# Reordering loads, waits and first blocks in a bidirectional encoder layer: ring loads before decay loads, a folded-key wait at its reader, the first up and gate blocks in 384 and 128 tokens

## The diff under test

Six edits. (1) At a tile's end the loads of the next tile's first two weights (fzf, gr) are issued before the queue waits for the end of the down projection and loads the tile's stored queries, which the decays use. (2) PE takes up M0 and M1 after the output projection, where they are read, not before it. (3) The first two up and gate blocks are done for 384 tokens, then the last 128 tokens are transposed and done. (4) In pass 1 the transposes of the keys move behind the next tile's fz projection, on PE and ACT. (5) In pass 2 ACT takes the logarithms of the forget gate before the Silu of gr, and DVE does the rotary steps between the decays. (6) At the start the loads of the constants are split and put behind those of x, and some of GpSimd's fills of memory and the waits for them are moved behind the first norms.

```diff
@@ pe_program, pass 1 @@
+    def k_tr(s):
+        ps = begin(DENSE, "kT", s)[:, :].bitcast(BF16)
+        for i in range(4):
+            pe.wait_ge(*M.at("krope", s, i))
+            ins = pe.transpose(ps[:, i * 128:(i + 1) * 128], M.qtok[:, s % 2, i * 128:(i + 1) * 128], M.identb[:])
+        ins.then_inc(M.full("kT", s), 1)
...
         if s:
+            k_tr(s - 1)
             kt_tr(s - 1)
             chunk_in(s - 1, 0)
...
-        ps = begin(DENSE, "kT", s)[:, :].bitcast(BF16)
-        for i in range(4):
-            pe.wait_ge(*M.at("krope", s, i))
-            ins = pe.transpose(ps[:, i * 128:(i + 1) * 128], M.qtok[:, s % 2, i * 128:(i + 1) * 128], M.identb[:])
-        ins.then_inc(M.full("kT", s), 1)
@@ pe_program, pass 2 @@
-        m0, M0 = weights("M0")
-        m1, M1 = weights("M1")
...
         tr(("n2", t, 1), ALL8)
+        m0, M0 = weights("M0")
+        m1, M1 = weights("M1")
+        mem_w = (M0, M1)
         mem_s(0)
...
-        for b in range(1, 4):
-            tr(("n3", t, b), ALL8)
+        tr(("n3", t, 1), ALL8)
+        tr(("n3", t, 2), ALL8)
+        normed("n3", t, 3)
+        n, wt = weights("up0")
+        ps = [begin(ALL8, part, t, i) for i in range(2) for part in ("g", "u")]
+
+        def first_up(c0, c1, last):
+            for o in range(4):
+                for k in range(KC):
+                    w0 = ((o ^ 1) * KC + k) * 128
+                    ins = pe.matmul(ps[o][:, c0:c1], wt[:, w0:w0 + 128], nT[:, k, c0:c1], start=(k == 0), stop=(k == KC - 1))
+                if last:
+                    ins.then_inc(M.full(("g", "u")[o % 2], t, o // 2), 1)
+
+        first_up(0, 384, False)
+        tr(("n3", t, 3), ALL8)
         normed("n3", t)
-        for jj in range(JF // 2):
+        first_up(384, T, True)
+        left(n, "u", t, 1)
+        for jj in range(1, JF // 2):
@@ act_program, pass 1: the eviction of kT follows the next tile's tanh @@
         if s:
+            k_evict(s - 1)
             s16(s - 1, 0)
@@ act_program, pass 2 @@
-        for hd in range(4):
-            act.wait_ge(*M.full_at("gr", t, hd))
-            act.activation(X1[:, OG0 + hd, :], M.ps("gr", t, hd)[:, :], AF.Silu).then_inc(M.evicted("gr", t, hd), 1)
         if t == 0:
             act.wait_ge(*M.at("vo_st0"))
         for hd in range(4):
             log_f(q, hd)
+        for hd in range(4):
+            act.wait_ge(*M.full_at("gr", t, hd))
+            act.activation(X1[:, OG0 + hd, :], M.ps("gr", t, hd)[:, :], AF.Silu).then_inc(M.evicted("gr", t, hd), 1)
         exps(q)
@@ dve_program, pass 2 @@
-        for hd in range(4):
-            decayed(q, hd)
-        for b in range(4):
+        def q_rope(b):
...
+        rope_at = {1: (0,), 2: (1,), 3: (2, 3)}
+        for hd in range(4):
+            decayed(q, hd)
+            for b in rope_at.get(hd, ()):
+                q_rope(b)
@@ pool_program, start: the fills of onesV, carry, U and V follow the first norms @@
@@ sp_program @@
     sp.dma_start(out=M.H[:, 0, :], in_=x_rows(0, 0)).then_inc(M.landing("x_ld0", "x", 0), 16)
-    sp.dma_start(out=M.con[:], in_=M.con_d).then_inc(M.landing("con_ld"), 16)
     sp.dma_start(out=M.G[:, GMIX, :], in_=M.gain_d[GMIX:GMIX + 1, :].partition_broadcast(128)).then_inc(M.landing("gain_ld0"), 16)
+    sp.dma_start(out=M.con[:, ident], in_=M.con_d[:, ident]).then_inc(M.landing("ident_ld"), 16)
     for b in range(1, 4):
         sp.dma_start(out=M.H[:, b, :], in_=x_rows(0, b)).then_inc(M.landing(f"x_ld{b}", "x", 0), 16)
+    rest = CON_AT["ident"][0]
+    sp.dma_start(out=M.con[:, 0:rest], in_=M.con_d[:, 0:rest]).then_inc(M.landing("con_ld"), 16)
+    sp.dma_start(out=M.con[:, rest + 128:NCON], in_=M.con_d[:, rest + 128:NCON]).then_inc(M.landing("con_ld"), 16)
...
             sp.dma_start(out=M.PF[:, 0:4, :], in_=M.ob_d[t + 1]).then_inc(M.landing("ob_ld", t + 1), 16)
-            ring_to(b0 + np_)
+            ring_to(b0 + np_ + 2)
             sp.wait_ge(*M.at(f"sq_st{(NT - 2 - t) % 2}", NT - 2 - t))
             for b in range(4):
                 sp.wait_ge(*M.full_at("dn", t, 1, b))
             sp.dma_start(out=M.X1[:, 4:8, :], in_=M.sqs_d[t + 1]).then_inc(M.landing("sq_ld", t + 1), 16)
```

More of the change, by code:

```diff
@@ L522, in pe_program @@
     normed("nm", 0, 2)
+    k_tr(q)
     kt_tr(q)
@@ L681, in mem_s @@
             pe.wait_ge(*M.evicted_at("tr", "n2", t, b))
-            for hp, wt in ((0, M0), (1, M1)):
+            for hp, wt in enumerate(mem_w):
                 toks(lambda k: nT[:, k, b * 128:(b + 1) * 128], wt, 512, ALL8, ("ms", t, b, hp))
@@ L831, in x_square, with k_evict @@
         square(("n1", s, b), M.H[:, b, :])
-    act.wait_ge(*M.at("const"))
+    def k_evict(s):
+        act.wait_ge(*M.full_at("kT", s))
+        tok0 = (NT - 1 - s) * T
+        act.copy(M.KT[:, tok0:tok0 + T], M.ps("kT", s)[:, :].bitcast(BF16)[:, 0:512]).then_inc(M.evicted("kT", s), 1)
     for b in range(4):
         x_square(0, b)
+    act.wait_ge(*M.at("const"))
     act.wait_ge(*M.at("lb_d"))
@@ L901, in act_program @@
         exps(s)
-        act.wait_ge(*M.full_at("kT", s))
-        tok0 = (NT - 1 - s) * T
-        act.copy(M.KT[:, tok0:tok0 + T], M.ps("kT", s)[:, :].bitcast(BF16)[:, 0:512]).then_inc(M.evicted("kT", s), 1)
     q = NT - 1
@@ L908, in act_program @@
     VmT = M.P[:, 4:8, :].rearrange("p a t -> p (a t)")
+    k_evict(q)
     s16(q, 0)
@@ L1183, in rope @@
         return ins, t1, PF[:, 5, 256:256 + 16 * nh].rearrange("p (h c) -> p h c", c=16), dv[:, :, 0:16]
+    dve.wait_ge(*M.at("ident_ld"))
+    dve.tensor_copy(M.identb[:], M.cs("ident")).then_inc(M.event("identb"), 1)
+    dve.wait_ge(*M.at("gain_ld0"))
+    for b in range(4):
+        scaled(("n1", 0, b), M.H[:, b, :], M.G[:, GMIX, :])
     dve.wait_ge(*M.at("con_ld"))
-    dve.tensor_copy(M.identb[:], M.cs("ident")).then_inc(M.event("identb"), 1)
     dve.tensor_copy(M.bandb[:, 0, :], M.cs("band_prev"))
     dve.tensor_copy(M.bandb[:, 1, :], M.cs("band_next"))
-    dve.wait_ge(*M.at("gain_ld0"))
     dve.wait_ge(*M.at("const"))
-    for b in range(4):
-        scaled(("n1", 0, b), M.H[:, b, :], M.G[:, GMIX, :])
     dve.wait_ge(*M.at("par_ld"))
@@ L1286, in dve_program @@
                 dve.wait_ge(*M.at(f"gain_ld{i}"))
-        for hd in range(4):
-            scan(q, hd)
-        centre(q)
-        for hd in range(4):
-            decayed(q, hd)
-        for b in range(4):
+        def q_rope(b):
             dve.wait_ge(*M.full_at("qa", t, b))
@@ L1303, in dve_program @@
             dve.tensor_tensor(out, t1, t2, ALU.add).then_inc(M.event("qrope", t, b), 1)
+        for hd in range(4):
+            scan(q, hd)
+        centre(q)
+        rope_at = {1: (0,), 2: (1,), 3: (2, 3)}
+        for hd in range(4):
+            decayed(q, hd)
+            for b in rope_at.get(hd, ()):
+                q_rope(b)
         ktok_evict(q)
@@ L1503, in pool_program @@
     pool.memset(M.sm[:, 48:49], EPS)
[L1504 to L1508, removed]
+    pool.memset(M.sm[:, 49:50], -0.5).then_inc(M.event("half"), 1)
+    pool.wait_ge(*M.at("half"))
     for i, (name, L) in enumerate(P1_SLOTS):
@@ L1513, in pool_program @@
         rstd(("n1", 0, b))
+    pool.memset(M.onesV[:], 1.0 / 128)
+    pool.memset(M.carry[:], 0.0)
+    pool.memset(M.U[:], 0.0)
+    pool.memset(M.V[:], 1.0).then_inc(M.event("const"), 1)
     casts = 0
@@ L1574, in x_rows @@
         return M.x_d[r0:r0 + 128, :]
+    ident = slice(CON_AT["ident"][0], CON_AT["ident"][0] + 128)
     sp.dma_start(out=M.H[:, 0, :], in_=x_rows(0, 0)).then_inc(M.landing("x_ld0", "x", 0), 16)
-    sp.dma_start(out=M.con[:], in_=M.con_d).then_inc(M.landing("con_ld"), 16)
     sp.dma_start(out=M.G[:, GMIX, :], in_=M.gain_d[GMIX:GMIX + 1, :].partition_broadcast(128)).then_inc(M.landing("gain_ld0"), 16)
+    sp.dma_start(out=M.con[:, ident], in_=M.con_d[:, ident]).then_inc(M.landing("ident_ld"), 16)
     for b in range(1, 4):
         sp.dma_start(out=M.H[:, b, :], in_=x_rows(0, b)).then_inc(M.landing(f"x_ld{b}", "x", 0), 16)
+    rest = CON_AT["ident"][0]
+    sp.dma_start(out=M.con[:, 0:rest], in_=M.con_d[:, 0:rest]).then_inc(M.landing("con_ld"), 16)
+    sp.dma_start(out=M.con[:, rest + 128:NCON], in_=M.con_d[:, rest + 128:NCON]).then_inc(M.landing("con_ld"), 16)
     sp.dma_start(out=M.par[:], in_=M.par_d).then_inc(M.landing("par_ld"), 16)
```

## The computation

```python
n = rms_norm(h, norm_mix)                     # 1. token mixing
q_r, fz_f, fz_b, i_r, g_r, q_a, k_a, v_a, gate_r, gate_a = split(n @ w_in)
f = lb + (1 - lb) * sigmoid(fz)               # forget gates, log f, decays
o = gla_chunkwise(q, 1 - f_fwd, log f_fwd, i) + backward scan of the same
y_rec = (norm(o) * silu(g_r)) @ w_br_rec
y_att = window_gqa_sink(rope(q_a), rope(k_a), v_a) @ w_br_att
h = h + (sigmoid(gate_r) * y_rec + sigmoid(gate_a) * y_att) @ w_out
n = rms_norm(h, norm_mem)                     # 2. attention into 256 memory rows
p = softmax((n @ w_q) @ k_mem.T);  h = h + (p @ v_mem) @ w_o
n = rms_norm(h, norm_ffn)                     # 3. SwiGLU with a conv of width 3
u, g = split(n @ w_up);  h = h + (silu(conv3(g)) * u) @ w_down
out = rms_norm(h, final_norm)
```

## Baseline

| what | value |
|---|---|
| median of 3 runs | 3140.93 us |
| the profiled execution, its own time | 3136.43 us |
| its span on the slowest core (core 2) | 3134.9 us |
| spans of the 8 cores | 3115.2 to 3134.9 us |
| busy in the span: PE, DVE, ACT, POOL | 83%, 52%, 40%, 5% |
| granted TensorE clock, mean of core 2 | 0.873 of full speed |
| chain that ended last: PE, DVE, issue, DMA, ACT | 71%, 9%, 7%, 6%, 5% |

### Profiler output for the unedited kernel

The page is one execution under the profiler, slowest core; times in us unless marked ns, Lnnn a source line. Parts: engine busy times, 40 slices in busy tenths (PEclk is TensorE's granted clock), DMA queues, the critical chain, the costliest instruction groups (busy, mean ns, idle before and its releaser), DMA issues.

```text
span 3134.9 us, 45693 instructions; the slowest of 8 cores (3115.2 to 3134.9 us)
## 1 busy us (share of the span) xinstructions
PE 2590.2 (83%) x13737; PEld 1263.9 (40%) x13960; DVE 1645.0 (52%) x3563; ACT 1262.8 (40%) x2182; POOL 159.1 (5%) x347
## 2 busy tenths in 40 slices
PE   3778788688968896979698979897889788987988
PEld 1344445334434443434343434343444344433443
DVE  1666665545545464546354735463646264626463
ACT  3556655434233433433243324332433243324331
POOL 1111010000000000000000000000000000000000
PEclk9888888789978898789878986999799969996999
DMA  8777878622442244134513351335133503450332
GB/s 184 144 157 156 165 154 156 205 95 108 155 161 84 106 159 171 56 120 146 196 41 135 131 211 41 133 133 211 35 134 139 212 22 127 148 187 25 138 135 89
DMA packets 68359, 415.74 MB, mean 133 GB/s; under 512 B 8071, under 2 KB 8071, under 8 KB 37020
## 3 DMA queue, kind: packets, MB, share of 16 engines
q1 hardware_dynamic: 59356, 355.11, 31.9%
q0 software_dynamic: 8768, 57.71, 10.8%
HBM read 407.48 MB, written 75.03 MB: 154 GB/s over the span
## 4 chain that ended last, share of the span: by engine, by line
PE 71%; DVE 9%; issue 7%; DMA 6%; ACT 5%; POOL 1%; DVEq 0%; SPq 0%; ACTq 0%; POOLq 0%
PE ps L405 39%; PE ps L412 10%; PE ps L750 10%; PE ps L602 2%; DMA sb_wring<-wscr 2%; PE ps L475 2%; PE ps L473 2%; DMA sb_wring<-mscr 2%; PE ps L617 1%; PE ps L460 1%; ACT sb_HG L800 1%; DMA sb_H<-x 1%; PE ps L420 1%; DVE sb_H L1377 1%; PE ps L449 1%
## 5 line engine op out<-in xcount | busy, mean ns | idle before, releaser
L405 PE MATMUL ps<-sb_nT,sb_wring 128*128 128x512 bf16 (+1 forms) x4873 | 1148.7, 394 | 110.5 <-DMA sb_wring<-wscr 72.1
L405 PEld LDWEIGHTS ps<-sb_nT,sb_wring 128*128 128x128 bf16 x4992 | 502.6, 102 | 726.6 <-issue 210.3
L784 ACT ACTIVATE sb_ntok<-sb_H 128x1024 bf16<-128x1024 f32 x130 | 137.5, 1058 | 538.4 <-DVE sb_H L1470 271.1
L750 PE MATMUL ps<-sb_wring,sb_X 128*128 128x512 bf16 x1376 | 304.4, 379 | 1.7
L1047 ACT ACTIVATE sb_PF<-ps,sb_par 128x512 f32<-128x512 f32 x176 | 136.8, 777 | 392.3 <-PE ps L405 389.9
L412 PE MATMUL ps<-sb_wring,sb_nT 128*128 128x512 bf16 (+1 forms) x1241 | 280.0, 378 | 7.6 <-ACT sb_nT L789 5.4
L1443 DVE SCALAR_TENSOR_TENSOR sb_PF<-ps,sb_par,sb_PF 128x511 f32<-128x511 f32 x176 | 131.9, 750 | 196.9 <-ACT sb_PF L1047 196.9
L750 PEld LDWEIGHTS ps<-sb_wring,sb_X 128*128 128x128 bf16 x1408 | 137.3, 98 | 167.2 <-issue 2.2
L1076 DVE SCALAR_TENSOR_TENSOR sb_ntok<-sb_H,sb_ss,sb_G 128x1024 bf16<-128x1024 f32 x96 | 123.0, 1282 | 153.1 <-POOL sb_ss L1495 142.9
L1085 DVE TENSOR_TENSOR_SCAN sb_HG<-sb_con,sb_HG 128x512 f32<-128x512 f32 x64 | 78.2, 1223 | 215.4 <-ACT sb_HG L800 215.3
L1493 POOL TENSOR_SCALAR sb_ss<-sb_ss 128x1 f32<-128x1 f32 x131 | 38.6, 295 | 2874.7 <-ACT sb_ntok L784 2874.6
(11 more groups left out here) (161 smaller groups left out, 3264.2 us busy)
## 6 DMA issues: line engine op xcount, KB each, us to landing
sb_wring<-wscr SPq DMA_DIRECT2D x160, 1024.0 KB, 5.0
sb_wring<-wscr SPq DMA_DIRECT2D x80, 768.0 KB, 5.5
sb_H<-x SPq DMA_DIRECT2D x64, 512.0 KB, 10.1
sb_wring<-mscr SPq DMA_DIRECT2D x32, 1024.0 KB, 5.5
wscr<-wall POOLq DMA_DIRECT2D x20, 1024.0 KB, 16.8
out<-sb_H POOLq DMA_DIRECT2D x32, 512.0 KB, 14.4
sb_wring<-wall POOLq DMA_DIRECT2D x11, 1024.0 KB, 12.2
ntscr<-sb_nT SPq DMA_DIRECT2D x8, 1024.0 KB, 14.9
```

The lines of the kernel that those rows point to most:

```text
L405: ins = pe.matmul(ps[:, 0:N], wt[:, o:o + 128], rhs(k), start=(k == 0), stop=(k == nk - 1))
L750: ins = pe.matmul(ps[b][:, :], X1[:, jf, b * 128:(b + 1) * 128], wt[:, (jf % 8) * 512:(jf % 8 + 1) * 512], start=(jf == 0), stop=(jf == JF ...
L784: act.activation(M.ntok[:, i % 2, :], src, AF.Square, scale=1.0 / 32, accum_out=M.ss[:, i % 8:i % 8 + 1]).then_inc(M.event("sq", *nid), 1)
```

## Timing with the edit

New time over old: 0.9349, so faster.

The changed kernel took 2932.98 us (median of 4 runs, 2930.43 to 2948.75), the kernel before 3140.93 us beside it (median of 3 runs; a fourth took 3175.14 us and is not in the ratio). The ratio, which goes by the means (2936.3 and 3140.8 us), is 0.9349 with a 95% interval of 0.9307 to 0.9391: 204 us less, between 191 and 218. Runs in which one half of the chip ran at a lower clock are left out of every ratio, which leaves one run of the kernel with the ring loads alone, a time without an interval; in its other four the slowest core of the half that kept its clock took 3063.6 to 3077.8 us.

The account below looks back on a forecast made before the run. TensorE was taken to bound the kernel, with 71% of the chain that ended last; waits removed, 61 + 34 + 36 + 24 + 32 = 187 us, gave 2954 us. The forecast was 2957 us, range 2920 to 3010.

Parts of the forecast that it names:

- load of the next tile's first weights: Tile boundaries: of 72.1 us in 8 waits for fzf weights, seven waits go, 61 us, and nothing is given back.
- folded keys waited for where they are read: Before the output projection: 56.1 us in 8 waits, last merge hidden behind; about 4.3 us a tile go, 34 us.
- start: Start of the kernel: its edits were counted as zero.
- the clock: TensorE: shorter idle may also keep its clock up; no size given.
- The rotary estimate: Pass 2 rotary wait, 119.6 us: earlier scans, but more activation table loads; 4.5 us a tile saved, 36 us.
- The up and gate term: Norm wait ahead of the transposes (55.3 us) and last eviction, partly filled by 384 tokens: 3 us a tile, 24 us.
- The pass 1 term: Key transposes, 46.1 us of waits: next fz still needs PSUM banks, so 4.5 us in seven tiles, 32 us.

Follow-up runs that it names:

- the ring loads alone: Kernel before with only the loads of the next tile's first two weights (fzf, gr) ahead of the wait for the down projection's end: 3068.85 us, one run.

## Looking back

### Why the prediction was right

The forecast was 2957 us (2920 to 3010), as a sum of waits taken out of TensorE's order: 187 us. Measured were 2933 us, a ratio of 0.9349 (0.9307 to 0.9391), 204 us less. The main cause of the measured outcome is that TensorE waits less, in four places of each tile of pass 2 and at the tile boundaries of pass 1; two waits for weights, which left almost whole, are about two thirds of it, together with the lower clock that each left behind. On each of the three cores with all matmul records TensorE's idle time fell by 153 us and its busy time by 40 to 50 us. The bytes are the same (415.7 and 415.8 MB); what changed is the order of the instructions. With the load of the next tile's first weights moved ahead of the end of the down projection alone, the kernel took 3068.85 us beside 3148.65 (one run; 70 us less on core 2); with the wait for the folded keys moved to their reader alone, its ratio was 0.9807 (61 us). In TensorE's waits the two went from 72.1 and 56.1 us to 10.5 and 17.5 us.

| term | forecast | the edit alone, measured |
|---|---|---|
| load of the next tile's first weights | 61 us | 67 to 80 us, one run |
| folded keys waited for where they are read | 34 us | 61 us (51 to 70) |
| logarithms before Silu, rotary steps between decays | 36 us | 36 us (18 to 53) |
| first up and gate blocks, 384 then 128 tokens | 24 us | 16 us (10 to 22) |
| key transposes of pass 1 behind the next fz | 32 us | 26 us (15 to 37) |
| start | 0 | not run alone; in the changed kernel the first fz begins 2.4 us later |

The single edits sum to some 205 to 220 us, the change gave 204 (191 to 218): they add up within what was measured. The kernel before took 3148.65 us beside the first three of these edits and 3141.52 us beside the last two, so the first three figures may be some us too large. From fastest run to fastest run (3136.03 us before) the five edits give 67, 54, 34, 14 and 26 us, 195 in all, and the whole change 206. That is close to what the rows of single tiles add up to: 66 at the tile boundary, 53 at the folded keys, 37 at the rotary steps.

- The wait for the next tile's weights was said to go at seven of eight boundaries and not to come back before the attention. It did: with that edit alone, the rotary waits stayed at 75.7 and 43.9 us, the very values of the kernel before.
- At the folded keys the forecast looked for the next wait behind the one removed, the last merge on DVE, and priced the difference at 4.3 us a tile. The trace after shows 6.23 us become 2.18 us, 4.05 less. The term was still mis-sized, since it held only the idle time. Behind the wait of 6.2 us TensorE ran at clock 0.50 for the first 3.3 us, and 48 matmuls took 13.07 us; behind one of 2.2 us they run at 1.00 and take 10.52 us. That is 2.5 us a tile, 20 us in all. It was shown by itself: with 28 useless matmuls put into the unchanged wait, the kernel's ratio was 0.9907 (29 us less, 20 to 39; 19 from fastest run to fastest run). The forecast named the clock only as something that "may" help, with no price, though the trace before had it: 48 matmuls in 13.07 us is 0.272 us each, where later ones took 0.216.
- The same step was missing at the tile boundary: the first 64 matmuls behind the 7.8 us wait took 15.5 us, now 13.98; at seven boundaries about 11 us. The two clock terms, some 31 us by the rows of one tile, are more than the 17 us by which the sum of 187 us fell short of 204. Over whole cores TensorE's busy time fell by 40 to 50 us, so these two terms may not be all that the clock gave.
- The rotary estimate was right. The scans start 10 us after fz starts instead of 18.5, but the Silu and two more table loads of 1.28 us each then stand ahead of the exponentials. The last rotary step ends 32.3 us after the start of fz instead of 38.6; 1.6 of these 6.3 us are the faster fz, 4.7 are the reordering, where the forecast said 4.5. With the reordering alone the rotary waits fell from 119.6 to 79.4 us, 5.0 us a tile. The Trainium skill, page "ScalarE: Activation LUTs", section "What ACT_TABLE_LOAD costs", puts about 2.66 us on every switch, load and drain. By that figure the two would cost an estimated 5.3 us a tile, 2.7 us more than they took, and 2 of the 4.7 us would be left. The trace disagrees. ACT of the changed kernel:

```profile
2040.93 0.81 ACT L823 ACTIVATE sb_HG<-sb_HG,sb_sm 128x512 f32<-128x512 f32 x1
2041.75 1.28 ACT L971 ACT_TABLE_LOAD   x1
2043.05 2.06 ACT L971 ACTIVATE sb_X<-ps 128x512 bf16<-128x512 f32 x4
2045.13 1.28 ACT L829 ACT_TABLE_LOAD   x1
2046.42 0.63 ACT L829 ACTIVATE sb_HG<-sb_HG 128x512 f32<-128x512 f32 x1
```

  The Silu starts 1.31 us after the end of the logarithms' last step, the first exponential 1.31 us after the last Silu.
- The up and gate term was too large, 24 us against 16: the estimate left out that the 384-token part needs the eviction of the third transpose first, a wait of 3.3 us, and that the last part needs another, 1.25 us. The stage gained 1.8 us a tile, not 3.
- The pass 1 term counted seven boundaries at 4.5 us. A boundary gives 4.3 us, but the first gives none (21.7 us with and without the edit): there the decays wait for a store of 26.1 us. What the forecast had right was that the saved wait is not the 46.1 us listed but the part left over by the next wait, since fz needs the PSUM banks that the same rotary steps free; listed waits fell only from 46.1 to 40.8 us. The time fell by more than that: 11.7 of the 40.8 us stand at the first boundary, where the store and not the transposes sets the time, and at the second one the idle time between kv and fz fell from 6.7 us (3.56 + 0.83 + 0.79 + 0.78 at the four transposes and 0.77 behind them) to 3.26 us.

The overestimates (8 us at up and gate, 6 in pass 1, 2 in the idle part of the folded keys: 16 us) took back half of the missing clock (31 us); 15 us remain, close to the 17 us between sum and measurement. The mechanism was right; that a sum with mis-sized terms came within 1% of the time is in part luck.

### What to carry to other kernels

Price a wait of TensorE as its idle time less the wait that hides behind it, plus what the work behind it loses at the lower clock: compare the mean of the first matmuls behind the wait with that of later ones of the same shape. A queue that issues loads in program order should have the loads of the next stage ahead of any wait for the end of this one, and a semaphore wait for weights belongs at the instruction that reads them; moved alone, each of the two made this kernel 54 us faster or more and gave nothing back. Where the work behind the wait runs at the lower clock anyway, as the attention did here, there is no such loss. Waits in different stages of a serial engine added up here; for each of them the trace shows what stands behind it.

### What the runs showed of the hardware

- After 6.2 us idle TensorE's clock read 0.50 for the next 3.3 us of dense matmuls and 0.71 over the 4.0 us behind them; after 2.2 us idle it read 1.00. Filled with 28 matmuls and 1.45 us of wait, the clock read 1.00. In the attention the clock reads 0.50 though PE is busy all the time (33.0 of 33.0 us, in both kernels); what precedes it is a rotary wait of 11.9 us before the change and 9.8 us after.
- At the start two conversions of 128x128 elements on DVE, 0.23 and 0.30 us before the change, took 2.9 us each while GpSimd filled a large tile with a constant:

```profile
40.94 2.99 DVE L1216 CAST sb_bandb<-sb_con 128x128 bf16<-128x128 f32 x1
41.07 2.92 DVE L1217 CAST sb_bandb<-sb_con 128x128 bf16<-128x128 f32 x1
```
```profile
40.23 3.62 POOL L1544 MEMSET sb_V<- 128x4224 bf16 x1
```

  They end within 0.15 us of the fill's end (43.85 us). The Trainium skill, page "GPSIMD Engine Reference", section "1. Specifications", lists the SBUF interfaces as shared with VectorE, with contention for VectorE instructions in a 2-port mode or with two SBUF inputs. The timing here agrees that the two engines can hold each other up, but the trace doesn't show the mode of these one-input conversions, and no run took the fill away. The fill used to be over at 6.6 us. VectorE's conversion behind it in program order begins at 44.12 us, before the change at 41.69, and fz starts at 55.86 us and not 53.41: the same 2.4 us.
- In the kernel before, core 2 waited 72.1 us for the fzf weights in all and spanned 3134.9 us, cores 1 and 3 waited 56.7 and 53.9 us and spanned 3119 us; with the folded-key wait moved, it was cores 1 and 3 that waited longer (71.4 and 68.3 against 52.8 us on core 2). With the ring loads moved the eight spans lie within 9.4 us of one another instead of 19.7. Why some cores have the longer wait was not tried.
